# Seven products for a second quarter of the summed down blocks, product banks added up whole, and the norm sums moved into the second job

## The chip, the cores and the metric

One core of one Trainium2 chip runs the whole program in one launch. The metric is the device time in microseconds; three runs of the kernel before gave a median of 1203.43 (1203.41 to 1203.7). The profile is of one more execution. Engines go by their names in the profile: PE is TensorE, DVE VectorE, ACT ScalarE, POOL GpSimd, SP SyncE.

## The reference, cut to what matters

One decoder layer over 256 tokens of width 2048: three kinds of mixers, a cross-attention, then the MLP with a hidden width of 8192, and a final norm, all in fp32. The change touches mostly the MLP:

```python
u = jnp.einsum('bsd,df->bsf', rms_norm(x, g_mlp[l]), w_up[l])
x = x + jnp.einsum('bsf,fd->bsd', jnp.square(jax.nn.relu(u)), w_down[l])
return rms_norm(x, g_final)
```

and, with the norm sums, the factor of `rms_norm(x, g_cross[l])` before the cross-attention's queries and that of `rms_norm(x, g_mlp[l])` before `w_up`.

## The kernel before, in words

**Split weights.** Every fp32 operand is the sum of a rounded high part and the low rest, and a product is three matmuls: high by high, low by high, high by low. Weights arrive in 1 MB copies by SP, in four slots of `staged`. ACT makes a high *half* of 128 x 1024 from a slot (`split`, L433; in the down groups `down_high`, L719), DVE subtracts it from the weights for the low half (L813, `down_low`, L1133), and PE takes both. `w_high` and `w_low` hold four halves: ACT may fill half h once PE has done half h - 4 (`half_done`), DVE follows ACT (`high_ready`), PE follows DVE (`low_ready`), and SP may load a slot again when its low parts are made (`low_ready` too). Each engine takes its instructions in the order written; nothing overtakes.

**The MLP in quarters.** For each quarter of the hidden width, 16 up jobs (two halves each) make the hidden tiles: PE into one of four `bank`s, then ACT and DVE in turn: move, add, relu by the norm's factor, square, high and low part (`up`). In three of the quarters ("summed") the down product follows as two groups, for the left and the right 1024 output columns, into four `bank`s and four `extra`s of PSUM. The last quarter's down product runs in the transposed form of the up jobs, straight into `x`.

**A group before.** Its 16 hidden tiles are four units of four, each unit's weights two copies (`load_unit`, L313). Unit 0 is done by seven products of sums of 2 x 2 blocks (token halves, tile pairs, column halves): three products of blocks and of the token sums `part_s`, and four of sums of weights, which DVE makes in place (`sum_of_weights`, L1139, four a group). A *product half* (`s_half`, L1563) is six matmuls. Units 1 to 3 are done as they stand, in four *plain halves* of twelve matmuls each (`r_half`, L1543). The order on PE is S (three block products), unit 1, T (the four with sums of weights), unit 2, unit 3. `GROUP_HALVES` counts 20, as T's last half counts twice, so that the four slots stay in step.

Twelve `step`s of 512 columns on DVE (L1158) combine the product banks into `y` in each group; ACT moves one bank out for them (L742). The DVE writes them between low halves, by hand, in `down_group` (L1178), with the first lows of what comes next in `ahead`. `up_group` (L1115) makes the token sums of unit 0 in the first four up jobs.

**The hand-over.** A right group's first copies wait for lows 14 and 16 of the left group's 20; the next quarter's first up copies for the same places in the right group:

```python
load_unit(q, g, 0, SLOT_S[g], (last + H_B + 2, last + H_B + 4) if g else (at - 6, at - 4))
```

**The last quarter.** PE turns `y` by transposes between the up jobs (L1634) and DVE adds each turned tile to `x` (L1123).

**Norm sums.** POOL adds up the squares of `x`; PE sums them over partitions by a matmul with ones (`norm_sum`, L1350), for the x1 and x2 norms between the first and the second job of the stage; ACT turns the sum into the factor. After the x2 sums POOL clears `y` (L411), and DVE begins the MLP only when that is done:

```python
dve.wait_ge(factor_ready, N_X2 + 1)
dve.wait_ge(taken, BANKS + OUT_MLP)
dve.wait_ge(y_clear, 1)
```

## Time and profile before

| what | value |
|---|---|
| median of three runs | 1203.43 us |
| the profiled execution, and its span | 1203.42 us, 1201.6 us |
| PE busy | 1182.1 us (98%), 6776 matmuls |
| DVE, ACT, POOL busy | 853.1, 628.7, 177.8 us |
| PE's share of the chain that ended last | 93% |
| granted clock of PE, mean | 0.998 |

Matmuls are pipelined: one's duration is longer than the spacing from its start to the next start, and the spacing is what a matmul costs. A row of the timeline gives start, duration (of several merged ones where it says xN), engine, line, operation, tiles, shapes, and in brackets how long the engine was idle and what released it.

### The profile page before, as it was taken

To read this page: it belongs to the slowest core of one execution; us is meant where nothing else is said; L and a number is where in the kernel's file an instruction comes from. 1 tells how busy PE (TensorE), PEld (TensorE's weight loads), DVE (VectorE), ACT (ScalarE), POOL (GpSimd) and SP (SyncE) were. 2 spreads that over 40 slices of the span, in tenths; PEclk is the share of its full clock that TensorE was granted. 3 is DMA by queue.
4 is the path that set the end of the run, shared out by engine and by line. 5 is a ranking of instruction groups with operands and counts; after the bars stand their busy time and mean duration, and the time that the engine had idled before them with its cause. 6 is when DMAs were issued, how large, how long until landed. Compare 5 with 4: busy or idle time off the path is not lost.

```text
span 1201.6 us, 19272 instructions
## 1 busy us (share of the span) xinstructions
PE 1182.1 (98%) x6776; PEld 1035.6 (86%) x6776; DVE 853.1 (71%) x1149; ACT 628.7 (52%) x927; POOL 177.8 (15%) x177
## 2 busy tenths in 40 slices
PE   9999999999999999999999999999999999999996
PEld 7888899999989889888788888788888888888885
DVE  5758766786668867676887666877767787666554
ACT  6445455555645657555544555544655454555442
POOL 2907400030322404200000000000000000000341
PEclk9999999999999999999999999999999999999999
DMA  9674553443644543456456454547543746555531
GB/s 357 252 260 173 196 175 140 162 154 140 246 162 165 181 159 142 151 198 209 166 176 253 175 181 168 210 149 271 175 176 139 264 157 220 191 182 187 198 140 70
DMA packets 51455, 224.43 MB, mean 187 GB/s; under 512 B 3792, under 2 KB 4176, under 8 KB 31696
## 3 DMA queue, kind: packets, MB, share of 16 engines
q1 hardware_dynamic: 50688, 220.22, 50.8%
q10 hardware_dynamic: 720, 3.59, 0.8%
q8 instruction: 30, 0.49, 0.2%
q14 instruction: 17, 0.14, 0.0%
HBM read 221.69 MB, written 2.10 MB: 186 GB/s over the span
## 4 chain that ended last, share of the span: by engine, by line
PE 93%; DVE 3%; ACT 1%; issue 1%; POOL 1%; DMA 1%; SPq 0%; DVEq 0%; ACTq 0%; POOLq 0%
PE bank L1301 16%; PE bank L1298 16%; PE bank L1299 15%; PE extra L1557 6%; PE extra L1559 5%; PE extra L1558 5%; PE bank L1303 4%; PE bank L1305 4%; PE bank L1304 4%; PE bank L1344 3%; PE bank L1346 3%; PE bank L1345 3%; DVE w_low L813 1%; PE bank L1570 1%; PE bank L1571 1%
## 5 line engine op out<-in xcount | busy, mean ns | idle before, releaser
L813 DVE TENSOR_TENSOR w_low<-staged,w_high 128x1024 fp32r<-128x1024 f32 x311 | 390.0, 1269 | 145.5 <-ACT w_high L433 134.9
L433 ACT ACTIVATE w_high<-staged 128x1024 fp32r<-128x1024 f32 x304 | 314.6, 1053 | 189.8 <-PE bank L1301 81.2
L1299 PEld LDWEIGHTS bank<-part_a,w_low 128*128 128x128 f32 x1408 | 264.6, 188 | 61.4
L1298 PE MATMUL bank<-part_a,w_high 128*128 128x512 f32 x704 | 281.0, 399 | 0.0
L1301 PE MATMUL bank<-part_a,w_high 128*128 128x512 f32 x704 | 278.5, 396 | 0.0
L1299 PE MATMUL bank<-part_a,w_low 128*128 128x256 f32 x1408 | 276.8, 278 | 0.0
L719 ACT ACTIVATE w_high<-staged 128x1024 fp32r<-128x1024 f32 x114 | 118.9, 1058 | 108.9 <-PE extra L1559 92.0
L1133 DVE TENSOR_TENSOR w_low<-staged,w_high 128x1024 fp32r<-128x1024 f32 x114 | 137.4, 1221 | 33.8 <-ACT w_high L719 32.6
L361 POOL TENSOR_TENSOR squares<-x 128x256 f32<-128x256 f32 (+1 forms) x31 | 37.3, 1204 | 685.2 <-DVE x L1257 661.3
L1298 PEld LDWEIGHTS bank<-part_a,w_high 128*128 128x128 f32 x704 | 133.7, 190 | 0.6 <-DVE w_low L813 0.3
L1301 PEld LDWEIGHTS bank<-part_a,w_high 128*128 128x128 f32 x704 | 132.0, 187 | 0.0
L1557 PE MATMUL extra<-w_high,part_b 128*128 128x512 f32 x288 | 112.7, 391 | 3.2 <-DVE w_low L1133 2.2
L1559 PE MATMUL extra<-w_high,part_b 128*128 128x512 f32 x288 | 112.1, 389 | 0.0
L1558 PE MATMUL extra<-w_low,part_b 128*128 128x512 f32 x288 | 112.1, 389 | 0.0
L1303 PE MATMUL bank<-part_a,w_high 128*128 128x256 f32 x384 | 110.2, 287 | 0.1
L1305 PE MATMUL bank<-part_a,w_low 128*128 128x256 f32 x384 | 108.7, 283 | 0.0
L1304 PE MATMUL bank<-part_a,w_high 128*128 128x256 f32 x384 | 108.6, 283 | 0.0
L1098 DVE TENSOR_TENSOR part_b<-hidden,part_b 128x256 f32 (+1 forms) x64 | 27.2, 426 | 71.6 <-ACT part_b L701 71.6
L1303 PEld LDWEIGHTS bank<-part_a,w_high 128*128 128x128 f32 x384 | 73.7, 192 | 0.5 <-POOL part_a L375 0.4
L1304 PEld LDWEIGHTS bank<-part_a,w_high 128*128 128x128 f32 x384 | 73.6, 192 | 0.1
L1305 PEld LDWEIGHTS bank<-part_a,w_low 128*128 128x128 f32 x384 | 73.6, 192 | 0.0
L1557 PEld LDWEIGHTS extra<-w_high,part_b 128*128 128x128 f32 x288 | 54.0, 188 | 16.7 <-issue 5.1
(201 smaller groups left out, 1775.1 us busy)
## 6 DMA issues: line engine op xcount, KB each, us to landing
staged<-in_wup SPq DMA_DIRECT2D x64, 1024.0 KB, 4.8
staged<-in_wdown SPq DMA_DIRECT2D x64, 1024.0 KB, 5.0
staged<-in_wqk SPq DMA_DIRECT2D x32, 1024.0 KB, 4.8
staged<-in_wv SPq DMA_DIRECT2D x12, 1024.0 KB, 5.4
staged<-in_wbc SPq DMA_DIRECT2D x8, 1024.0 KB, 4.8
staged<-in_wmk SPq DMA_DIRECT2D x4, 1024.0 KB, 4.7
staged<-in_woa SPq DMA_DIRECT2D x4, 1024.0 KB, 4.8
staged<-in_wcq SPq DMA_DIRECT2D x4, 1024.0 KB, 4.8
```

The source lines that it names most:

```text
L433: nc.scalar.activation(w_high[:, job % 2, cols], staged[:, job % 4, cols], ACT.Copy).then_inc(high_ready, 1)
L813: tt(w_low[:, job % 2, cols], staged[:, job % 4, cols], f32(w_high[:, job % 2, cols]), ALU.subtract).then_inc(low_ready, 1)
L1133: tt(half_4d(w_low, h), src, f32(half_4d(w_high, h)), ALU.subtract).then_inc(low_ready, made)
L1298: mm(out[:, :], high, both, start=first, stop=False)
L1299: last = mm(out[:, 0:T], low, part[:, slot(kt), 0, :], start=False, stop=False)
L1301: last = mm(out[:, :], high, both, start=False, stop=last_tile)
L1303: mm(out[:, 0:T], high, part[:, slot(kt), 0, :], start=first, stop=False)
L1304: mm(out[:, 0:T], high, part[:, slot(kt), 1, :], start=False, stop=False)
L1305: last = mm(out[:, 0:T], low, part[:, slot(kt), 0, :], start=False, stop=last_tile)
L1557: mm(out[:, :], part_b[:, kt, 0, tokens], high, start=opens, stop=False)
L1558: mm(out[:, :], part_b[:, kt, 0, tokens], low, start=False, stop=False)
L1559: last = mm(out[:, :], part_b[:, kt, 1, tokens], high, start=False, stop=ends)
```

## The change

The unit 2 of a summed group is done by seven products as well, with units 1 and 3 plain. The order on PE becomes S1, unit 1 (four plain halves), T1, S2, unit 3's first two plain halves, T2, unit 3's last two. The products of units 0 and 2 accumulate in the same eight banks; at the group's end DVE adds the banks, two at a time (1024 columns), into eight running sums (`y`, now twice as large), and combines the sums once, in the last quarter's first eight up jobs, by six adds for each side. Token sums are made for two units. In the last quarter all transposes come in the second eight up jobs, and DVE adds two tiles at once. The last up job's plain half (unit 1's first) is made ahead of the hidden tile. Norm sums for x1 and x2 are issued in the middle of the second job's first half. POOL clears both halves of `y`, one after the other. Copies wait for other places. The diff, cut to its core:

```diff
-GROUP_HALVES = 20
-GROUP_STEPS = 12
+GROUP_HALVES = 24
+GROUP_STEPS = 4
-FREE_STEPS = 8
-H_SUMS, H_B, H_C = 7, 12, 16
+FREE_STEPS = 4
+H_S1, H_RA, H_T1, H_S2, H_RB, H_T2, H_RB_END = 0, 3, 7, 12, 15, 17, 22
...
-        SLOT_S, SLOT_RA, SLOT_RB, SLOT_RC = (0, 2), (2, 0), (2, 0), (0, 2)
+        SLOT_S1, SLOT_RA, SLOT_S2, SLOT_RB = (0, 2), (2, 0), (2, 0), (0, 2)
...
+                    for s, free in enumerate((-2, -2, H_RB + 2 - GROUP_HALVES, 0)):
+                        sp.wait_ge(low_ready, mlp(q)(2) + (H_MLP + free))
+                        sp.dma_start(staged[:, s, :], wup_in[q * 16 + s, :, :]).then_inc(landed[s], 16)
...
-                    load_unit(q, g, 0, SLOT_S[g], (last + H_B + 2, last + H_B + 4) if g else (at - 6, at - 4))
-                    load_unit(q, g, 1, SLOT_RA[g], (last + H_C + 2, at) if g else (at - 2, at))
-                    load_unit(q, g, 2, SLOT_RB[g], (at + 5, at + 7))
-                    load_unit(q, g, 3, SLOT_RC[g], (at + H_B, at + H_B))
-            load_up(3)
+                    load_unit(q, g, 0, SLOT_S1[g], (at - 2, at - 2) if g else (at - 6, at - 4))
+                    load_unit(q, g, 1, SLOT_RA[g], (at - GROUP_HALVES + H_RB + 2, at) if g else (at - 2, at))
+                    load_unit(q, g, 2, SLOT_S2[g], (at + H_RA + 2, at + H_RA + 4))
+                    load_unit(q, g, 3, SLOT_RB[g], (at + H_S2, at + H_S2))
...
-            nc.gpsimd.memset(y[:, :, :], 0.0).then_inc(y_clear, 1)
+            nc.gpsimd.memset(y[0], 0.0).then_inc(y_clear, 1)
+            nc.gpsimd.memset(y[1], 0.0).then_inc(y_clear, 1)
...
-                        r_tiles(q, 0, 3, SLOT_RA[0], 0, (0,))
+                        s_tiles(q, 0, H_S1, SLOT_S1[0], 0, (2,))
+                        r_tiles(q, 0, H_RA, SLOT_RA[0], 0, (0,))
+                        up(q, 3, s)
...
             def step(q, g, n):
...
+                pair = (banks_all, extras_all)[n // 2][:, n % 2 * 2:n % 2 * 2 + 2, :]
+                to = y[g][:, 2 * n:2 * n + 2, :]
+                dve.wait_ge(half_done, down_half(q, g) + (H_T2 + 1, H_T2 + 3, H_RB_END, GROUP_HALVES)[n])
+                tt(to, to, pair, ALU.add).then_inc(y_step, 1)
...
+                r_tile(q, g, H_RA + 3, ra, 3)
+                sum_of_weights(q, first, 2 * g, 3)
                 for n in range(4):
-                    s_sum(q, g, n)
...
+                    s_sum(q, g, H_T1, first, n)
+                s_tile(q, g, H_S2, second, 0)
+                s_tile(q, g, H_S2, second, 1)
+                s_tile(q, g, H_S2, second, 2)
+                sum_of_weights(q, second, 2 * g + 1, 0)
+                r_tile(q, g, H_RB, rb, 0)
+                sum_of_weights(q, second, 2 * g + 1, 1)
+                r_tile(q, g, H_RB + 1, rb, 1)
+                sum_of_weights(q, second, 2 * g + 1, 2)
+                s_sum(q, g, H_T2, second, 0)
+                sum_of_weights(q, second, 2 * g + 1, 3)
+                for n in range(1, 4):
+                    s_sum(q, g, H_T2, second, n)
+                r_tile(q, g, H_RB_END, rb, 2)
                 step(q, g, 0)
+                r_tile(q, g, H_RB_END + 1, rb, 3)
                 step(q, g, 1)
...
+                ahead(0)
                 step(q, g, 2)
+                ahead(1)
+                ahead(2)
                 step(q, g, 3)
...
                     if n < 3:
-                        s_tile(q, 1, n)
-                    else:
-                        sum_of_weights(q, 1, 0)
-                        r_tile(q, 1, 3, SLOT_RA[1], 0)
+                        s_tile(q, 1, H_S1, SLOT_S1[1], n)
+                    if n == 2:
+                        sum_of_weights(q, SLOT_S1[1], 2, 0)
+                    if n == 3:
+                        r_tile(q, 1, H_RA, SLOT_RA[1], 0)
...
-            dve.wait_ge(y_clear, 1)
+            dve.wait_ge(y_clear, 2)
...
+                    if between is not None and n == count // 2:
+                        norm_sum(between, extra[3])
...
+            def s_products(q, g, first, unit, opens):
+                s_half(q, g, first, bank[0], block_of(unit, 0, 0), opens, not opens)
+                if opens:
+                    pe.wait_ge(y_step, q * (2 * GROUP_STEPS) + (FREE_STEPS + g * GROUP_STEPS - 1))
+                s_half(q, g, first + 1, extra[0], block_of(unit, 1, 0), opens)
+                if opens:
+                    pe.wait_ge(y_step, q * (2 * GROUP_STEPS) + (FREE_STEPS + g * GROUP_STEPS))
+                pe.wait_ge(s_low, q * 4 + (unit + 2))
+                s_half(q, g, first + 2, extra[2], sum_of(unit, 3), opens)
...
+                s_products(q, g, H_S1, 0, True)
                 for n in range(4):
-                    r_half(q, g, 3, n, 1)
+                    r_half(q, g, H_RA + n, n, 1)
...
+                s_sum_products(q, g, H_T1, 0, True)
+                s_products(q, g, H_S2, 2, False)
+                for n in range(2):
+                    r_half(q, g, H_RB + n, n, 3)
+                s_sum_products(q, g, H_T2, 2, False)
+                for n in range(2, 4):
+                    r_half(q, g, H_RB_END + n - 2, n, 3)
```

## Rows read from the trace of the kernel before

**Rows 1.** The page's head: span, and busy time of PE, PEld, DVE, ACT, POOL.

```profile
span 1201.6 us, 19272 instructions
PE 1182.1 (98%) x6776; PEld 1035.6 (86%) x6776; DVE 853.1 (71%) x1149; ACT 628.7 (52%) x927; POOL 177.8 (15%) x177
```

**Rows 2.** Waits of PE: us in total, times, longest.

```profile
PE extra L1557 <- DVE w_low L1133: 2.2, 2, 1.1
PE extra L1353 <- POOL acc L370: 2.0, 2, 1.1
PE extra L1557 <- issue: 1.1, 1, 1.1
```

**Rows 3.** Window of one group: length; PE, PEld, DVE, ACT, POOL busy; clock; DMA.

```profile
617.50:659.70 42.20, 42.20 (x189) 34.83 (x188) 34.58 (x36) 20.53 (x20) 0.00 (x0) 1.00 0.61 225
```

**Rows 4.** Timeline of PE, a left group's block products and first plain half.

```profile
747.36 0.39 PE L1570 MATMUL bank<-w_high,part_b 128*128 128x512 f32 x1
...
751.22 0.39 PE L1572 MATMUL extra<-w_high,part_s 128*128 128x512 f32 x1
752.70 0.49 PE L1557 MATMUL extra<-w_high,part_b 128*128 128x512 f32 x1 [1.09 <-DVE w_low L1133]
```

**Rows 5.** Groups of instructions, costliest first: busy us, mean ns | idle before.

```profile
L1133 DVE TENSOR_TENSOR w_low<-staged,w_high 128x1024 fp32r<-128x1024 f32 x114 | 137.4, 1221 | 33.8 <-ACT w_high L719 32.6
L719 ACT ACTIVATE w_high<-staged 128x1024 fp32r<-128x1024 f32 x114 | 118.9, 1058 | 108.9 <-PE extra L1559 92.0 <-PE bank L1572 12.3 <-PE extra L1572 3.6
L1148 DVE TENSOR_TENSOR staged<-staged 128x1024 f32<-128x1024 f32 x24 | 29.2, 1218 | 0.0
L1176 DVE TENSOR_TENSOR values<-values,extra 128x512 f32<-128x512 f32 x24 | 16.5, 686 | 3.3 <-PE extra L1559 2.9
```

**Rows 6.** Timeline of DVE in a left group, unit 1 and T.

```profile
575.24 1.22 DVE L1148 TENSOR_TENSOR staged<-staged 128x1024 f32<-128x1024 f32 x1
576.37 1.22 DVE L1133 TENSOR_TENSOR w_low<-staged,w_high 128x1024 fp32r<-128x1024 f32 x1
...
590.12 1.23 DVE L1133 TENSOR_TENSOR w_low<-staged,w_high 128x1024 fp32r<-128x1024 f32 x1 [1.63 <-ACT w_high L719]
```

**Rows 7.** Timeline of PE and ACT, T's third half to unit 2's first.

```profile
591.41 0.39 PE L1570 MATMUL bank<-w_high,part_s 128*128 128x512 f32 x1
591.61 1.06 ACT L719 ACTIVATE w_high<-staged 128x1024 fp32r<-128x1024 f32 x1 [1.60 <-PE bank L1572]
...
594.14 0.40 PE L1557 MATMUL extra<-w_high,part_b 128*128 128x512 f32 x1
```

**Rows 8.** SP's issues (ns, times) in 591.4:592.5; landing there and in 633.5:634.5.

```profile
L317 SPq DMA_DIRECT2D staged<-in_wdown x2: 372/372/372, 591.5 to 592.1; - x2
...
DMA to landing us min/median/max: 5.8/6.9/7.9
...
DMA to landing us min/median/max: 5.0/6.1/7.1
```

**Rows 9.** Timeline of PE, the x1 norm's sum.

```profile
408.91 0.48 PE L1353 MATMUL extra<-acc,square 128*128 128x256 f32 x1 [0.88 <-POOL acc L370]
```

**Rows 10.** Timeline of POOL, DVE and PE behind the x2 norm's sum.

```profile
487.82 3.53 POOL L411 MEMSET values<- 128x4096 f32 x1
491.77 1.23 DVE L813 TENSOR_TENSOR w_low<-staged,w_high 128x1024 fp32r<-128x1024 f32 x1 [5.28 <-POOL values L411]
...
495.75 2.36 DVE L813 TENSOR_TENSOR w_low<-staged,w_high 128x1024 fp32r<-128x1024 f32 x2 [0.52 <-ACT w_high L433]
...
497.03 0.19 PEld L1298 LDWEIGHTS bank<-part_a,w_high 128*128 128x128 f32 x1 [0.33 <-DVE w_low L813]
```

**Rows 11.** Window of the last quarter's up jobs, columns as in group 3.

```profile
1010.00:1105.00 95.00, 95.00 (x559) 82.92 (x558) 64.01 (x97) 50.64 (x81) 0.00 (x0) 1.00 0.50 178
```

**Rows 12.** Timeline of PE and a window, both behind the last matmuls.

```profile
1191.81 0.70 PE L1652 MATMUL extra<-squares,square 128*128 128x256 f32 x2 [0.98 <-ACT squares L798]
...
1195.00:1200.00 5.00, 0.00 (x0) 0.00 (x0) 3.27 (x3) 0.00 (x0) 0.00 (x0) 0.62 0.90 351
```

More of the change, by code:

```diff
@@ L1158, in step @@
             def step(q, g, n):
-                left, right = (slice((2 * g + col) * 512, (2 * g + col + 1) * 512) for col in range(2))
-                y11, y12, y21, y22 = y[:, 0, left], y[:, 0, right], y[:, 1, left], y[:, 1, right]
-                u, v = common[:, 0, :], common[:, 1, :]
-                to, one, two = ((y11, y11, u), (u, u, bank[2][:, :]), (v, u, bank[3][:, :]),
-                                (u, u, bank[1][:, :]), (y22, y22, bank[1][:, :]), (y21, y21, v),
-                                (y12, y12, u), (y22, y22, v), (y11, y11, extra[0][:, :]),
-                                (y21, y21, extra[2][:, :]), (y12, y12, extra[1][:, :]),
-                                (y22, y22, extra[3][:, :]))[n]
@@ L1306, in half_job, with job_of @@
                 return last
-            def job_of(off, job, n_out, part, ready=None, wide=True, slot=lambda kt: kt):
+            def job_of(off, job, n_out, part, ready=None, wide=True, slot=lambda kt: kt, between=None):
                 pe.wait_ge(taken, off(1) + (n_out + 1))
@@ L1317, in job_of @@
                     half_job(off, job, half, bank[job % 4], part, 8 * half, wide=wide,
-                             slot=slot, waits=waits).then_inc(half_done, 1)
+                             slot=slot, waits=waits, between=None if half else between).then_inc(half_done, 1)
             def short_jobs(job, n_out, part, at, waits={}):
@@ L1552, in r_half @@
                     for t in range(QT):
-                        out = extra[2 * t + n // 2]
+                        out = extra[2 * (n // 2) + t]
                         tokens = slice(t * P, (t + 1) * P)
                         opens = unit == 1 and n % 2 == 0 and k == 0 and t == 1
-                        ends = unit == 3 and n % 2 == 1 and k == 1
+                        ends = unit == 3 and n % 2 == 1 and k == 1 and (n, t) != (1, 1)
                         mm(out[:, :], part_b[:, kt, 0, tokens], high, start=opens, stop=False)
@@ L1560, in r_half, with s_half @@
                 last.then_inc(half_done, 1)
-            def s_half(q, g, h, out, tiles, ends=False, opens=True, done_by=1):
+            def s_half(q, g, h, out, tiles, opens=False, ends=False, done_by=1):
                 pe.wait_ge(low_ready, down_half(q, g) + (h + 1))
```

327 lines of the change are left out of this document (160 added, 167 removed).

## The prediction

> **What bounds the kernel now.** First the page's head: TensorE is busy 98% of the span, VectorE 71% [rows 1], so the time is TensorE's work plus its waits. The view of waits shows how little that is: its three largest entries come to 5.3 us, 3.3 of them in three waits of the first plain half of a left group; two of them name the low weights, one stands as "issue" at the same matmul [rows 2]. The window of one whole group shows the reserve of the others: 42.2 us without a pause of TensorE, VectorE busy 34.6 and ScalarE 20.5 [rows 3]. The reader is to see two things: matmuls taken out of a summed group are worth their full spacing, and VectorE has only 7.6 us a group to give.
>
> **Matmuls removed.** Within the products the spacing is (751.22 - 747.36)/17 = 0.227 us [rows 4]; a product half (6 matmuls) takes 1.36 us, a plain half (12) 2.72. A group had 7 product and 12 plain halves, 186 matmuls, 42.2 us [rows 3]; now 14 and 8, 180 matmuls, 40.9 us. Six groups times 6 matmuls: **-8.2 us**.
>
> **The first plain half.** 751.22 to 752.70 is 1.48 where 0.23 would do [rows 4]; the low half came late because VectorE and ScalarE finished the last hidden tile first. The change puts that half ahead of the tile. The second plain half then follows the tile; its low part is ready within 0.2 us of its turn. Three quarters at 1.25, less 0.1: **-3.4** (-3.8 to -3.2).
>
> **VectorE's bill for a group.** One 1024-wide subtraction or sum of weights takes 1.22 us [rows 5] and starts 1.135 after the one before (575.24, 576.37) [rows 6]. Now 22 lows, 8 weight sums and 4 steps: 34 x 1.135 = 38.6 of TensorE's 40.9. A wide step from PSUM does not occur before; two 512-wide ones take 1.37 [rows 5], a 1024-wide one from SBUF 1.22; I take 1.2 (1.1 to 1.4), nearest in width. ScalarE has 22 halves of 1.06 [rows 5], 23 us: not the bound. So VectorE still fits on average, but hardly, and its queue is in order; what counts is where it has to stand still.
>
> **Wait 1, the plain half behind the second block products (six groups).** Count from the start of T1. Its last low half ends 0.06 us before T1's second half does (590.12 + 1.23 against 591.41) [rows 6, 7], at 2.66. Only then may SyncE copy the last weights; the row of the same place before shows issue at 591.5, 0.15 later, and landing in 5.8 [rows 8], in the right group 5.0 [rows 8]. ScalarE's 1.06, VectorE's 1.23 and 0.2 between them follow: the plain half can start at 10.3 to 11.1. TensorE is there after 4 + 3 product halves, at 9.5. VectorE's order alone gives the low end too: T1 ends at 5.44, the last block product's low at most 2.53 later (the chain 591.41, 591.61, 594.14 takes 2.73 up to the matmul [rows 7], of which 0.2 go off), then a weight sum and this low: 10.3. Cost 0.8 to 1.6, taken 1.2: **+7.2** (+4.8 to +9.6). Before, the same pair of copies fed the last plain unit, and another plain unit ran between issue and use.
>
> **Wait 2, from the left group to the right (three times).** Call the start of that plain half W. VectorE goes on with sum, low, sum, low, sum, low, low, low: the last T2 low ends at W + 9.0. TensorE, with 4 plain and 4 product halves, leaves the group at W + 16.3. The right group's first weights go into the slots of the second products, so both copies wait for that last T2 low; before, they went out with six and four plain halves of the group still to come. The first block product needs both. Two copies issued back to back: the second lands 0.6 + 7.9 = 8.5 after the first issue, in the other pair 0.6 + 7.1 = 7.7 [rows 8]; a third copy follows them in SyncE's queue and is due later. With 0.15 and 2.5 behind, the first product starts at W + 19.4 to 20.2, 3.1 to 3.9 late. VectorE stands at its low meanwhile, and behind it are queued a step, two block lows, a weight sum and the last step: 5 x 1.135. The third product's bank waits for that last step: W + 25.1 to 25.9 instead of W + 16.3 + 2.7. Loss 6.1 to 6.9, taken 6.5: **+19.5** (+18.3 to +20.7).
>
> **Wait 3, from the right group to the next quarter (three times).** The next quarter's first two copies wait for the same low. First landing 5.0 to 5.8 after issue, then 2.5: W + 16.7 to 17.5 against 16.3. Taken 0.9 (0.4 to 1.3): **+2.7**. The second up job (16 matmuls of 512 and 16 of 256 columns, 5.6 us) comes that much later and its copy 2.7 later: hidden.
>
> **Norm sums.** For x1, TensorE waits 0.88 us [rows 9]; half a half-job later the sum is there: **-0.9**. The factor comes some 0.5 us later; ScalarE and VectorE have more than a job until their next half is due, so it costs nothing. For x2 the same wait goes, but it isn't what sets the next half-job: VectorE waits 5.28 us for GpSimd's clearing of 4096 columns, 3.53 us from 487.82, and the chain from there ends with the low half at 495.75 that TensorE takes at 497.03 [rows 10]. Now GpSimd clears twice as much, ahead of the same signal: everything in that chain 3.5 later, **+3.5** (+3.2 to +3.7).
>
> **Moved at no cost.** Token sums of the third job group repeat, on VectorE and ScalarE, what the first group does without a wait of TensorE [rows 2]. In the last quarter, 12 combining adds (under 10 us by [rows 5]) replace most of the 16 adds; VectorE has 31 of 95 us free there [rows 11], and the transposes are as many. Wider PSUM tensors, renamed memory: nothing.
>
> **Sum.** -8.2 - 3.4 - 0.9 + 3.5 + 7.2 + 19.5 + 2.7 = +20.4. The profiled execution has 1203.42 us, 1.8 around its span of 1201.6 [rows 1], the median 1203.43, so they may be taken as one: **1223.8 us**. With all low ends +14.5 (1218), with all high ends +25.7 (1229).
>
> **Rivals.** *The clock falls in the new pauses.* After TensorE's last matmuls, at 1192.5, the granted clock of 1195 to 1200 reads 0.62, a mixture of 2.4 and 1.2 GHz; inside the kernel it reads 1.00 [rows 3, 11], pauses of 1.1 us notwithstanding [rows 2, 12]. The pause of wait 2 (3.1 to 3.9 us) and that behind the x2 sum lie between (some 3.7: the first low half now ends at 491.77 + 1.23 + 3.5 = 496.5; TensorE, which began the second half of that job at 497.03 after 0.3 of waiting, is at its first half 2.8 + 1.1 earlier, 492.8). Each fall costs from nothing (products wait for VectorE anyway) to one plain half at half speed, 2.7: four places, up to +10.9, around 1230, at most 1240. The Trainium skill (TensorE: Matmul & The Clock Gate, "HAM oscillation — how this bites in real kernels") warns of just such waits for copies: the clock goes down in the pause and work after it starts slow. By that rule it is this rival, by the rows either can be.
>
> *The copies are in time, VectorE's order is not.* Then the waits shrink: ten entries of VectorE follow W + 9.0 up to the last step, which ends at W + 20.4, and wait 2 is 1.5; wait 1 is 0.8, wait 3 nothing: 1223.8 - 15.0 - 2.4 - 2.7 = 1203.7, no change. It needs both landings within about 5 us of the T2 low; the pairs took 7.7 and 8.5 [rows 8].
>
> *Faster: VectorE stays ahead of the hand-over.* Place: the right group's third product, the mechanism being a queue that has its last step done before it is due. It decides from the point where that step ends within 2.7 us of the last plain half; then the copies were in time as well and waits 1 to 3 are gone: 1203.4 - 12.5 + 3.5 = 1194.4. For it speak the 7.6 us of reserve [rows 3], against it that this bill leaves 2.3. The intended saving is also short of itself in the x2 sum, which doesn't save its wait, in every case.
>
> **How the numbers follow.** Forecast as summed 0.60, with falls of the clock 0.25, no change 0.07, faster 0.08. The time is that of the first, 1223.8. The range 1212 to 1238 takes in the first two with the ends of their terms and some room below for copies that land earlier than any seen; it leaves out 0.15. A measurement can tell about 0.2%, 2.4 us, from no change: faster 0.08, same 0.07, slower 0.85.
>
> **What would show it.** Right: 180 matmuls a group; three pauses of TensorE over 3 us at the right group's first product, released by a low half that waits for a copy, and a further one of some 2 us at the third; some 1 us at the plain half behind the second block products, six times; no wait at the first plain half of a quarter; VectorE's wait for GpSimd near 8.8 us. Wrong: copies of the right group issued before the last T2 low, or TensorE without pauses there; a granted clock under 1.00 in mid-span would put the second case in place of the first.

## The result, and the profile after

The changed kernel takes **1221.2 us** (median of four runs, 1218.8 to 1222.0), beside 1203.5 for the kernel before on the same chip: ratio 1.0143, 95% interval 1.0126 to 1.0161, so slower by 17.7 us. The forecast was 1223.8 (1212 to 1238), with slower at 0.85. The profiled run is the fastest of the four, 1218.81 us; its own difference to the profiled run before is 15.4 us, and the terms below are measured against that.

The page's head, beside [rows 1]:

```profile
span 1217.0 us, 18901 instructions
...
PE 1183.4 (97%) x6740; PEld 1031.9 (85%) x6740; DVE 894.8 (74%) x1177; ACT 646.5 (53%) x945; POOL 183.6 (15%) x178
```

36 matmuls fewer, as counted, and yet TensorE's busy time rose by 1.3 us: some of its matmuls now run with the lower clock (below). The waits that stand out (us in total, times, longest), beside [rows 2]:

```profile
ACT w_high L735 <- DMA staged<-in_wdown: 25.9, 9, 6.2
...
DVE w_low L826 <- POOL y_right L426: 8.7, 1, 8.7
PE banks L1599 <- DVE w_low L1146: 8.3, 3, 2.9
...
PE banks L1329 <- DVE w_low L826: 4.2, 2, 3.8
...
PE extras L1586 <- DVE w_low L1146: 4.0, 6, 0.8
...
PE extras L1599 <- DVE values L1174: 3.0, 3, 1.3
```

TensorE's are the places that the forecast named. `banks L1599` with three waits of 2.9 is the right group's first product, `extras L1599` its third, `extras L1586` with six waits the plain half behind the second block products, and `banks L1329` the first up job behind the x2 norm's sum, at a pause that VectorE's 8.7 us wait for GpSimd sets (its 3.8; the other 0.4 is the first up job of the second quarter). The entry of three waits of [rows 2] at the first plain half is gone. TensorE in the first left group and at its hand-over (the timeline: start, duration; in brackets idle time and releaser):

```profile
599.47 0.39 PE L1601 MATMUL extras<-w_high,part_s 128*128 128x512 f32 x1
600.43 0.50 PE L1586 MATMUL extras<-w_high,part_b 128*128 128x512 f32 x1 [0.57 <-DVE w_low L1146]
...
616.72 0.39 PE L1588 MATMUL extras<-w_high,part_b 128*128 128x512 f32 x1
619.82 0.70 PE L1599 MATMUL banks<-w_high,part_b 128*128 128x512 f32 x1 [2.71 <-DVE w_low L1146]
620.32 0.63 PE L1600 MATMUL banks<-w_low,part_b 128*128 128x512 f32 x1
620.75 0.63 PE L1601 MATMUL banks<-w_high,part_b 128*128 128x512 f32 x1
...
625.40 0.50 PE L1599 MATMUL extras<-w_high,part_s 128*128 128x512 f32 x1 [1.01 <-DVE values L1174]
...
626.89 0.39 PE L1586 MATMUL extras<-w_high,part_b 128*128 128x512 f32 x1
```

The plain half starts 0.96 behind the matmul before it, where 0.23 would do. The right group's first product starts 3.10 behind the left group's last matmul, its third at 625.40 instead of 616.72 + 0.23 + 12 x 0.227 = 619.67: 5.7 us lost. VectorE's timeline shows what it waited for, and ScalarE's one row of the stretch:

```profile
605.97 3.49 DVE L1146 TENSOR_TENSOR w_low<-staged,w_high 128x1024 fp32r<-128x1024 f32 x3
...
613.46 1.22 DVE L1174 TENSOR_TENSOR values<-values,banks 128x1024 f32<-128x1024 f32 x1
618.45 1.23 DVE L1146 TENSOR_TENSOR w_low<-staged,w_high 128x1024 fp32r<-128x1024 f32 x1 [3.77 <-ACT w_high L735]
619.59 1.22 DVE L1174 TENSOR_TENSOR values<-values,extras 128x1024 f32<-128x1024 f32 x1
620.72 2.35 DVE L1146 TENSOR_TENSOR w_low<-staged,w_high 128x1024 fp32r<-128x1024 f32 x2
622.99 1.22 DVE L1160 TENSOR_TENSOR staged<-staged 128x1024 f32<-128x1024 f32 x1
624.13 1.22 DVE L1174 TENSOR_TENSOR values<-values,extras 128x1024 f32<-128x1024 f32 x1
```

```profile
617.36 3.90 ACT L735 ACTIVATE w_high<-staged 128x1024 fp32r<-128x1024 f32 x4 [5.98 <-DMA staged<-in_wdown]
```

The last low half of T2 ends at 605.97 + 3.49 = 609.46. The copies go out then; ScalarE waits 5.98 us for the second of them, VectorE stands 3.77 us at the low half behind it, and the last running sum (624.13), for which the third product waits, is sixth in the queue from there. SyncE's issues at that moment, and how long after its own issue each copy landed:

```profile
L327 SPq DMA_DIRECT2D staged<-in_wdown x3: 368/505/513, 609.5 to 610.5; - x3
...
DMA to landing us min/median/max: 5.0/7.3/9.4
```

Three copies issued within 1.0 us: the first lands after 5.0 us, the second after 7.3, the third after 9.4. Last, the granted clock of TensorE in two windows around the hand-over (columns as in [rows 3]):

```profile
616.00:621.00 5.00, 2.29 (x8) 1.58 (x8) 2.55 (x3) 3.64 (x4) 0.00 (x0) 0.89 1.05 387
621.00:626.00 5.00, 3.99 (x13) 2.79 (x13) 5.00 (x5) 2.37 (x3) 0.00 (x0) 0.77 0.19 68
```

It fell behind the pause, and the matmuls at 620.32 and 620.75 above are 0.43 apart, not 0.227: the lower of the two levels, 1.2 GHz. The trace shows such falls at 497.0, 619.9, 800.8 and 978.3 us, the four places that the rival of the clock had named, and nowhere else before the end.

### The profile page after: what moved, and what is told of

Read it like the earlier page. It is cut to its first block, busy times and chain, and to the rows that moved or that the text cites. A ratio compares the mean times of both kernels' runs of the same rounds, so it can differ in the third digit from the quotient of the medians.

```text
span 1217.0 us, 18901 instructions
## 1 busy us (share of the span) xinstructions
PE 1183.4 (97%) x6740; PEld 1031.9 (85%) x6740; DVE 894.8 (74%) x1177; ACT 646.5 (53%) x945; POOL 183.6 (15%) x178
## 3 DMA queue, kind: packets, MB, share of 16 engines
q10 hardware_dynamic: 720, 3.59, 0.8%
## 4 chain that ended last, share of the span: by engine, by line
PE 83%; DVE 7%; DMA 4%; issue 3%; ACT 2%; POOL 1%; SPq 0%; DVEq 0%; ACTq 0%; POOLq 0%
PE banks L1329 15%; PE banks L1332 15%; PE banks L1330 15%; PE banks L1334 4%; PE banks L1336 4%; PE banks L1335 4%; PE banks L1375 3%; PE banks L1377 3%; PE banks L1376 3%; DMA staged<-in_wdown 3%; PE extras L1586 2%; PE extras L1588 2%; PE extras L1587 2%; DVE w_low L1146 2%; DVE staged L1160 1%
## 5 line engine op out<-in xcount | busy, mean ns | idle before, releaser
L826 DVE TENSOR_TENSOR w_low<-staged,w_high 128x1024 fp32r<-128x1024 f32 x311 | 389.3, 1267 | 140.4 <-ACT w_high L448 127.3
L1330 PEld LDWEIGHTS banks<-part_a,w_low 128*128 128x128 f32 x1408 | 265.4, 188 | 61.9
L1329 PE MATMUL banks<-part_a,w_high 128*128 128x512 f32 x704 | 281.1, 399 | 4.2 <-DVE w_low L826 4.2
L1332 PE MATMUL banks<-part_a,w_high 128*128 128x512 f32 x704 | 279.0, 396 | 0.0
L1330 PE MATMUL banks<-part_a,w_low 128*128 128x256 f32 x1408 | 277.5, 278 | 0.0
L1146 DVE TENSOR_TENSOR w_low<-staged,w_high 128x1024 fp32r<-128x1024 f32 x132 | 158.7, 1221 | 38.6 <-ACT w_high L735 36.8
L1329 PEld LDWEIGHTS banks<-part_a,w_high 128*128 128x128 f32 x704 | 133.9, 190 | 5.5 <-issue 4.1
L1332 PEld LDWEIGHTS banks<-part_a,w_high 128*128 128x128 f32 x704 | 132.4, 188 | 0.0
L1334 PE MATMUL banks<-part_a,w_high 128*128 128x256 f32 x384 | 110.1, 287 | 0.1
L1336 PE MATMUL banks<-part_a,w_low 128*128 128x256 f32 x384 | 108.7, 283 | 0.0
L1335 PE MATMUL banks<-part_a,w_high 128*128 128x256 f32 x384 | 108.6, 283 | 0.0
L1586 PE MATMUL extras<-w_high,part_b 128*128 128x512 f32 x192 | 75.4, 393 | 4.0 <-DVE w_low L1146 4.0
L1588 PE MATMUL extras<-w_high,part_b 128*128 128x512 f32 x192 | 74.8, 390 | 0.0
L1587 PE MATMUL extras<-w_low,part_b 128*128 128x512 f32 x192 | 74.8, 389 | 0.0
L1334 PEld LDWEIGHTS banks<-part_a,w_high 128*128 128x128 f32 x384 | 73.7, 192 | 0.5 <-POOL part_a L389 0.4
L1335 PEld LDWEIGHTS banks<-part_a,w_high 128*128 128x128 f32 x384 | 73.6, 192 | 0.1
L1336 PEld LDWEIGHTS banks<-part_a,w_low 128*128 128x128 f32 x384 | 73.6, 192 | 0.0
L712 ACT ACTIVATE hidden<-spare 128x256 f32<-128x256 f32 x64 | 26.8, 418 | 86.6 <-DVE spare L1107 86.6
L1111 DVE TENSOR_TENSOR part_b<-hidden,part_b 128x256 fp32r<-128x256 f32 x64 | 27.2, 426 | 61.4 <-ACT part_b L714 61.4
```

The costliest lines, as they stand in the source:

```text
L826: tt(w_low[:, job % 2, cols], staged[:, job % 4, cols], f32(w_high[:, job % 2, cols]), ALU.subtract).then_inc(low_ready, 1)
L1146: tt(half_4d(w_low, h), src, f32(half_4d(w_high, h)), ALU.subtract).then_inc(low_ready, made)
L1329: mm(out[:, :], high, both, start=first, stop=False)
L1330: last = mm(out[:, 0:T], low, part[:, slot(kt), 0, :], start=False, stop=False)
L1332: last = mm(out[:, :], high, both, start=False, stop=last_tile)
L1334: mm(out[:, 0:T], high, part[:, slot(kt), 0, :], start=first, stop=False)
```

## Experiments

The ratio of each run is to the kernel before on the same chip, with its 95% interval. The kernel before had medians of 1203.36 to 1203.55 in these comparisons.

### VectorE waits later for the clearing

```diff
-            dve.wait_ge(y_clear, 2)
             dve.sem_inc(y_step, FREE_STEPS)
...
+                dve.wait_ge(y_clear, 2)
                 down_group(q, 0, next_group(q))
```

> VectorE waits for GpSimd's clearing just before the first running sums are added to instead of before the first up job; nothing else. Theory (the x2 term: the doubled clearing sets the first low half of the last job group): the 4.2 us pause at the first up job is gone, together with the fall of the clock behind it, so 1221.2 - 3.9 = 1217.3 us (1216.3 to 1218.0); the four hand-overs and the waits behind the second block products stay as they are. Rival (the pause comes from the norm sum that moved, not from the clearing): no change, 1221.2.

Measured 1215.46 us, ratio 1.0097 (1.0080 to 1.0113): 5.8 us less than the change. The rival is out, and the gain is larger than expected, beyond the range given. By TensorE's timeline the first up quarter (487.19 to the first product of the left group) shrinks from 87.97 us to 82.84, by 5.13. What the clearing sets stands in VectorE's timeline of the change, its first two low halves behind the wait:

```profile
494.12 1.22 DVE L826 TENSOR_TENSOR w_low<-staged,w_high 128x1024 fp32r<-128x1024 f32 x1 [8.75 <-POOL y_right L426]
...
498.02 2.36 DVE L826 TENSOR_TENSOR w_low<-staged,w_high 128x1024 fp32r<-128x1024 f32 x2 [0.52 <-ACT w_high L448]
```

In the run with the late wait they start at 489.48 and 493.39, 4.64 and 4.63 earlier. In the change TensorE paused 4.16 - 0.23 = 3.93 us for the first of them, then took 3.98 us for that half-job instead of 2.78, as the clock had fallen, and began the next at 499.48. But the second low half would not have let it begin before 499.30 in any case (in the run with the late wait TensorE follows it by 1.28, 494.67 against 493.39). So 4.6 of the 5.13 are VectorE's late chain, and the fall of the clock cost about 0.5 in the end, 0.2 here and 0.3 in the next half-job.

The profiled runs lie only 3.2 us apart (1215.61 and 1218.81): at two of the three hand-overs to the next quarter the first up job starts 1.40 and 1.18 us late in this run, in the change 0.58 at one.

The run also had, by chance, a hand-over without a fall of the clock, its third. Windows of the second and the third, in the same position (columns as before):

```profile
792.00:797.00 5.00, 2.16 (x8) 1.05 (x6) 3.04 (x3) 3.90 (x4) 0.00 (x0) 0.97 1.05 388
797.00:802.00 5.00, 3.86 (x11) 2.68 (x11) 5.00 (x6) 2.12 (x2) 0.00 (x0) 0.69 0.09 32
972.00:977.00 5.00, 2.25 (x9) 1.25 (x8) 2.86 (x3) 3.90 (x4) 0.00 (x0) 1.00 1.05 387
977.00:982.00 5.00, 2.59 (x11) 1.76 (x11) 5.00 (x5) 2.11 (x2) 0.00 (x0) 1.00 0.15 54
```

At 0.97 and 0.69 in one, 1.00 in the other, the way from the left group's last matmul to the right group's first plain half is 10.47 us and 10.35. TensorE was merely busy longer (3.86 against 2.59 us in the later window) in the same time.

### Other places for the copies

Each unit's two copies go into slots that come free at different times, and a product waits for the copy that has its blocks:

```diff
-        SLOT_S1, SLOT_RA, SLOT_S2, SLOT_RB = (0, 2), (2, 0), (2, 0), (0, 2)
+        SLOT_S1, SLOT_RA, SLOT_S2, SLOT_RB = ((0, 1), (1, 3)), ((2, 3), (2, 0)), ((2, 3), (2, 0)), ((1, 0), (3, 1))
...
-                    for s, free in enumerate((-2, -2, H_RB + 2 - GROUP_HALVES, 0)):
+                    for s, free in ((3, H_RB + 2 - GROUP_HALVES), (0, H_T2 + 3 - GROUP_HALVES), (2, -2), (1, 0)):
...
-                    load_unit(q, g, 0, SLOT_S1[g], (at - 2, at - 2) if g else (at - 6, at - 4))
-                    load_unit(q, g, 1, SLOT_RA[g], (at - GROUP_HALVES + H_RB + 2, at) if g else (at - 2, at))
+                    load_unit(q, g, 0, SLOT_S1[g], (at - GROUP_HALVES + H_RB + 2, at - GROUP_HALVES + H_T2 + 3) if g else (at - 6, at - 4))
+                    load_unit(q, g, 1, SLOT_RA[g], (at - 2, at))
...
-                    load_unit(q, g, 3, SLOT_RB[g], (at + H_S2, at + H_S2))
+                    load_unit(q, g, 3, SLOT_RB[g], (at + H_T1 + 3, at + H_S2))
...
-                    if n == 0:
-                        arrived(q, slot, use)
-                        arrived(q, slot + 1, use)
-                    down_high(q, g, first + n, by_pair(slot + (n == 2), n > 0))
+                    if n != 1:
+                        arrived(q, slot[n == 2], use)
+                    down_high(q, g, first + n, by_pair(slot[n == 2], n > 0))
```

> The change's order of VectorE is kept; only the places of the staged weights are dealt out otherwise, so that a unit's two copies go into slots that come free at different times, and a product waits only for the copy that holds its blocks. The right group's first copy goes out after the second plain half behind the second block products, its second after the third low of T2. Theory (wait 2 is mostly the copies, the rest VectorE's order): the pause at the right group's first product goes, the one at its third stays, 1.9 to 2.1 us; wait 1 stays at 0.7 to 0.9, because a sum of weights stands in front of that low half until 1.2 us after the copy has landed; wait 3 goes. 1221.2 - 11.7 = 1209.5 us (1208 to 1211.5). Rival (the copies are in time, VectorE's order sets it all): within 2 us of 1221.2. Rival (the copies are all of it): 1221.2 - 17.7 - 4.9 - 0.3 = 1198.

Measured 1207.55 us, ratio 1.0033 (1.0020 to 1.0045): 13.7 us less than the change, 2.0 more than expected and 0.5 beyond the range. TensorE in the left group and at the hand-over:

```profile
600.82 0.50 PE L1585 MATMUL extras<-w_high,part_b 128*128 128x512 f32 x1 [0.55 <-DVE w_low L1145]
...
621.88 0.50 PE L1598 MATMUL extras<-w_high,part_s 128*128 128x512 f32 x1 [1.69 <-DVE values L1173]
```

The pause at the first product and all falls of the clock but the one behind the clearing are gone; the third product is late by 2.08 - 0.23 = 1.85 us, close to the 1.9 to 2.1 worked out for VectorE's order alone, and the plain half behind the second block products is as late as ever. Both rivals are out. A down part of a quarter takes 85.54 to 85.66 us instead of 89.94 to 90.02, so 4.4 us less where 3.9 was expected.

### VectorE's order alone

```diff
-                sum_of_weights(q, second, 2 * g + 1, 0)
                 r_tile(q, g, H_RB, rb, 0)
-                sum_of_weights(q, second, 2 * g + 1, 1)
+                sum_of_weights(q, second, 2 * g + 1, 0)
                 r_tile(q, g, H_RB + 1, rb, 1)
-                sum_of_weights(q, second, 2 * g + 1, 2)
+                sum_of_weights(q, second, 2 * g + 1, 1)
                 s_sum(q, g, H_T2, second, 0)
+                sum_of_weights(q, second, 2 * g + 1, 2)
+                s_sum(q, g, H_T2, second, 1)
                 sum_of_weights(q, second, 2 * g + 1, 3)
-                for n in range(1, 4):
+                for n in range(2, 4):
                     s_sum(q, g, H_T2, second, n)
...
                 ahead(1)
-                ahead(2)
                 step(q, g, 3)
+                ahead(2)
                 ahead(3)
...
-                    if n == 2:
-                        sum_of_weights(q, SLOT_S1[1], 2, 0)
                     if n == 3:
                         r_tile(q, 1, H_RA, SLOT_RA[1], 0)
+                        sum_of_weights(q, SLOT_S1[1], 2, 0)
```

> The copies are kept as in the change; VectorE takes the low half of the plain half behind the second block products ahead of the first sum of weights, the sums one place later, and the last running sum ahead of the third block product's low half. Theory: alone it gives nothing. At wait 1 the copy's landing then sets the low half 0.1 us earlier than the sum of weights did; at wait 2 the copies still set the first product, and what the last sum of a group gains is lost again in T2, whose third low half comes 0.4 to 0.8 us late. 1221.2 us (1219 to 1224). Rival (VectorE's order sets the waits): 1221.2 less the 4.9 of wait 1 and some 4 at the third product, 1212.

Measured 1225.92 us, ratio 1.0181 (1.0164 to 1.0197): 4.7 us *more* than the change, outside the range given. TensorE's timeline, and VectorE's row in front of the first of the two:

```profile
600.79 0.49 PE L1586 MATMUL extras<-w_high,part_b 128*128 128x512 f32 x1 [0.48 <-DVE w_low L1146]
...
609.88 0.50 PE L1599 MATMUL banks<-w_high,part_s 128*128 128x512 f32 x1 [0.61 <-DVE w_low L1146]
```

```profile
599.51 1.23 DVE L1146 TENSOR_TENSOR w_low<-staged,w_high 128x1024 fp32r<-128x1024 f32 x1 [0.97 <-ACT w_high L735]
```

The step on wait 1 held: 0.87 instead of 0.96, and VectorE now stands 0.97 us idle in front of that low half, which waits for ScalarE and so for the copy. What failed is the step "lost again": I had taken T2's delay as absorbed in wait 2. It is 0.77 us here (609.88 less 0.23 behind its predecessor at 608.88) and 0.70 to 0.78 in all six groups, 4.4 together, and it moves the last low of T2, and with it the copies, so the pauses behind it stay or grow. Between the profiled runs (1228.29, the slowest of four, and 1218.81, the fastest) T2 takes 6.35 to 6.42 us instead of 5.45 to 5.50, 5.5 in all, and the first up jobs of the next quarters start 1.57, 1.13 and 0.51 late, 2.6 more than in the change; these are most of the 9.5 us. The rival, with a gain of 9, is out.

### The three together

The edits above in one kernel, with no other change.

> The three edits together. Theory: wait 1 goes altogether, though neither edit alone moves it (two bounds that lie 0.1 us apart), and wait 2 keeps only what VectorE's queue costs, some 0.8 a quarter; T2 loses 0.4 a group. 1221.2 - 3.9 - 17.7 + 2.4 - 0.3 - 4.9 + 2.4 = 1199.2 us (1195 to 1204), so level with the kernel before or some 4 us below it. Rival (the waits are the price of running sums whatever the order): 1205 to 1210, the sum of the gains of the three alone or less.

Measured **1196.93 us**, ratio 0.9942 (0.9925 to 0.9958): below the kernel before. The gains of the three alone add to 5.8 + 13.7 - 4.7 = 14.8; together they give 24.3. Wait 1, which neither edit moved, is gone in all six groups; no fall of the clock is left before the end. What is left of TensorE's pauses in the first left group and behind it:

```profile
603.66 0.50 PE L1598 MATMUL banks<-w_high,part_s 128*128 128x512 f32 x1 [0.42 <-DVE w_low L1145]
...
615.38 0.47 PE L1598 MATMUL extras<-w_high,part_s 128*128 128x512 f32 x1 [0.46 <-DVE w_low L1145]
```

That is 0.5 to 0.6 us in each T2 and 0.5 to 0.6 at each third product, both behind low halves of VectorE.

### The sums of weights in another order

As the three together, and the four sums from B22 - B12 on (the same four numbers up to rounding), the first of them ahead of the second block products' low halves. T's products and the running sums follow that order, and two up copies of the next quarter change places:

```diff
-                to, left, right = ((b11, b12, b11), (b12, b22, b12), (b22, b22, b11), (b21, b21, b22))[n]
-                tt(to, left, right, ALU.subtract).then_inc(weight_made, 1)
+                to, left, right = ((b12, b22, b12), (b11, b12, b11), (b22, b22, b11), (b21, b21, b11))[n]
+                tt(to, left, right, ALU.add if n == 1 else ALU.subtract).then_inc(weight_made, 1)
...
+                dve.wait_ge(landed[second[1]], q * 128 + 16 * (JOB_MLP // 4 + 4 + 2 * g + 1 + 1))
+                sum_of_weights(q, second, 2 * g + 1, 0)
                 s_tile(q, g, H_S2, second, 0)
...
-                s_half(q, g, first, bank[1], sum_of(unit, 0), opens, not opens)
-                s_half(q, g, first + 1, bank[3], sum_of(unit, 2), opens, not opens)
-                s_half(q, g, first + 2, bank[2], sum_of(unit, 1), opens, not opens)
+                s_half(q, g, first, bank[3], sum_of(unit, 2), opens, not opens)
+                s_half(q, g, first + 1, bank[2], sum_of(unit, 1), opens, not opens)
+                s_half(q, g, first + 2, bank[1], sum_of(unit, 0), opens, not opens)
...
+                step(q, g, 1)
                 r_tile(q, g, H_RB_END, rb, 2)
                 step(q, g, 0)
                 r_tile(q, g, H_RB_END + 1, rb, 3)
-                step(q, g, 1)
```

> All three edits of the earlier run, and the sums of weights worked out in another order: B22 - B12 first, which needs no low half before it and fits into VectorE's 1.4 us pause ahead of the second block products; then B11 added to it, then the other two from that; T's products follow in the same order, each bank with its own running sum. Theory (the 0.5 us in each T2 and 0.6 us at each right group's third product that are left are VectorE's queue, 12 entries from the first block product's low half to the third of T2, one too many): both go, 1196.9 - 3.0 - 1.8 = 1192.1 us (1190.5 to 1194). Rival (they are the landing of a copy): 1196.9.

Measured **1191.95 us**, ratio 0.9905 (0.9890 to 0.9920), 11.6 us below the kernel before and the best of all. The page's head, then the one wait of its matmuls in the groups that the waits show, then VectorE's timeline at the second block products:

```profile
span 1189.8 us, 18902 instructions
...
PE 1174.0 (99%) x6740; PEld 1028.2 (86%) x6740; DVE 894.7 (75%) x1177; ACT 646.3 (54%) x945; POOL 181.5 (15%) x178
```

```profile
PE extras L1584 <- DVE w_low L1145: 1.0, 6, 0.2
```

```profile
587.55 1.22 DVE L1157 TENSOR_TENSOR staged<-staged 128x1024 f32<-128x1024 f32 x1
589.00 5.08 DVE L1145 TENSOR_TENSOR w_low<-staged,w_high 128x1024 fp32r<-128x1024 f32 x4 [0.23 <-ACT w_high L735]
```

The sum at 587.55 stands where VectorE had 1.36 us idle; T2 and the third product start without a pause, the right group's first plain half 4.31 to 4.39 us behind the left group's last matmul (the spacing alone makes 18 x 0.227 + 0.23 = 4.3; 10.2 to 10.5 in the change). What remains is 0.3 us at the third plain half of each group's last unit (0.54 to 0.57 from start to start). A pause of 0.91 us at one next quarter's first up job, in the three together (660.79, behind an up copy), is gone too; whether the order, the moved copies or chance removed it is not shown.

### The norm sums and the clearing in the kernel before

Three runs of the kernel *before* with one part each: the two norm sums moved as in the change (its `between`); the same, with the wait for the clearing moved too; and the kernel before with its clearing doubled:

```diff
             nc.gpsimd.memset(y[:, :, :], 0.0).then_inc(y_clear, 1)
+            pool.wait_ge(y_clear, 1)
+            nc.gpsimd.memset(y[:, :, :], 0.0).then_inc(y_clear, 1)
...
-            dve.wait_ge(y_clear, 1)
+            dve.wait_ge(y_clear, 2)
```

> The kernel before with the two norm sums moved into the second job, and nothing else of the change. Theory (the forecast's: x1's wait goes; for x2 the clearing sets the next low half and the move saves nothing there): 1203.55 - 1.1 = 1202.45 us (1202.1 to 1202.8), with VectorE's wait for GpSimd some 5.3 us as before. Rival (both moves save their wait): 1203.55 - 2.4 = 1201.1.

> As the run beside it, and VectorE waits for the clearing only before the first down group. Theory: the clearing was what hid the x2 gain; 1203.55 - 1.1 - 1.3 = 1201.1 us (1200.7 to 1201.6), the 1.3 being what the first up quarter of the run with the late wait took less than that of the kernel before (487.94 to 572.39 against 486.92 to 570.03). Rival (the clearing bound nothing before the change): 1202.45, the same as the run beside it.

> The kernel before with its 4096 columns cleared twice ahead of the same signal. Theory (the term of the forecast, and the clock's fall on top of it): the chain behind the clearing moves by 3.5 us and the first up job behind the pause runs with the lower clock, 1.2 us: 1203.55 + 4.7 = 1208.3 us (1207.6 to 1208.8). Rival (the pause alone): 1207.1. Rival (GpSimd's clearing is covered): 1203.6.

Measured 1202.55 us (ratio 0.9991, 0.9982 to 1.0000), 1201.28 (0.9980, 0.9971 to 0.9989) and 1207.50 (1.0032, 1.0020 to 1.0044). In the first the wait behind the clearing lives on (the waits), in front of TensorE's next half (its timeline):

```profile
DVE w_low L813 <- POOL values L411: 5.3, 1, 5.3
```

```profile
495.98 0.50 PE L1300 MATMUL bank<-part_a,w_high 128*128 128x512 f32 x1 [0.87 <-DVE w_low L813]
```

From the last matmul of the first up job to the first product of the left group it takes 86.00 us, as before (85.98): x2's gain is nil, as forecast, and the 1.0 us are x1's. With the wait moved it takes 84.82. So the clearing had cost the kernel before 1.2 us, and it was this that hid the x2 gain. Doubled, it costs 4.0 more, less than the 4.7 expected and just under its range; the rival of the pause alone (1207.1) comes nearer. VectorE's first two low halves behind the clearing, and TensorE's pause:

```profile
495.36 1.23 DVE L815 TENSOR_TENSOR w_low<-staged,w_high 128x1024 fp32r<-128x1024 f32 x1 [8.85 <-POOL values L413]
...
499.33 2.36 DVE L815 TENSOR_TENSOR w_low<-staged,w_high 128x1024 fp32r<-128x1024 f32 x2 [0.52 <-ACT w_high L435]
```

```profile
496.73 0.64 PE L1300 MATMUL bank<-part_a,w_high 128*128 128x512 f32 x1 [2.50 <-DVE w_low L815]
```

The low halves start 3.59 and 3.58 later than in [rows 10], as the forecast has it for a doubled clearing. The pause is 2.67 (2.90 from start to start), and the half-job behind it runs at the lower clock; but the next one had waited 0.33 for its low half already [rows 10], and that is now 3.58 later. Of the 4.0, the lower clock added only the 0.4 beyond that.

### Work that keeps the clock up

Twelve matmuls into a free bank at the hand-over; they compute nothing that is used.

```diff
+                if g == 1:
+                    pe.wait_ge(y_step, steps - 2)
+                    for n in range(12):
+                        mm(bank[3][:, :], part_b[:, 0, 0, 0:P], part_b[:, 0, :, :].rearrange("p a n -> p (a n)"),
+                           start=True, stop=True)
                 pe.wait_ge(y_step, steps - 3)
```

> The change with 12 matmuls of 512 columns (2.7 us) into a bank that is free, put on TensorE between the left group's last plain half and the right group's first product, where it pauses for 2.9 us; they compute nothing that is used. Theory (the falls of the clock at the three hand-overs are hidden, since the products behind them wait for VectorE): the granted clock stays at 1.00 there, the right group's third product starts as late as before, 8.7 us behind the last matmul of the left group, and the time is that of the change within 1 us, 1220.2 to 1222.2. Rival (each fall costs what it cost behind the clearing, 1.2 to 1.6 us): 1221.2 less 3.6 to 4.8, 1216.4 to 1217.6.

Measured 1221.46 us, ratio 1.0150 (1.0133 to 1.0167), within 0.3 us of the change. The edit did less than meant: in the second and third quarters the clock fell all the same, at 805.6 and 986.5, but only *behind* the right group's third product. In the first it stayed up; two windows there:

```profile
616.00:621.00 5.00, 5.00 (x22) 3.55 (x20) 2.93 (x3) 3.91 (x4) 0.00 (x0) 1.00 1.05 387
621.00:626.00 5.00, 2.63 (x11) 1.89 (x11) 5.00 (x5) 2.12 (x2) 0.00 (x0) 1.00 0.12 43
```

Beside the change's 0.89 and 0.77 TensorE now has the full clock, and is idle for nearly half of the second window instead. From the left group's last matmul to the right group's first plain half it takes 10.19 us; in the change, with the fall, 10.17. In the other two quarters the fall came when the plain halves were due. Windows from the first of the four plain halves to T1, first and second quarter:

```profile
626.53:637.43 10.90, 10.90 (x50) 9.01 (x48) 9.87 (x9) 4.25 (x4) 0.00 (x0) 1.00 0.57 192
805.87:818.23 12.36, 12.36 (x50) 10.07 (x48) 9.79 (x9) 4.24 (x4) 0.00 (x0) 0.87 0.49 170
```

The four halves take 1.5 us longer (12.49 us, 1.6 longer, in the third quarter). So the equal total is no test by itself: the edit moved two falls to where they cost something, and its profiled run (1220.98) is 2.2 above the change's. What rules the rival out is the one hand-over here that kept the clock, and the one in the run with the late wait: neither was shorter by more than 0.1 us. (The 1.2 to 1.6 of the expectation had put the whole rest behind the clearing down to the clock; there it was 0.4 to 0.5.)

### Only the copy that is needed

```diff
-                    if n == 0:
-                        arrived(q, slot, use)
-                        arrived(q, slot + 1, use)
+                    if n != 1:
+                        arrived(q, slot + (n == 2), use)
```

> The change, but the first two block products wait only for the copy that holds their blocks and the third for the second copy; slots, issues and orders stay. Theory: the low half in front of which VectorE's queue stands gets its data with the first landing, 2.7 us earlier, and all that is queued behind it up to the last running sum moves by as much: the pause at the right group's first product goes, the third product starts 2.8 us earlier; three times 2.8, 1221.2 - 8.4 = 1212.8 us (1211.5 to 1214.5). Rival (the third product waits for the second copy, so only the first two come earlier): within 2 us of 1221.2.

Measured 1214.04 us, ratio 1.0083 (1.0066 to 1.0100): 7.2 us less than the change, in the range, 1.2 short of the sum. VectorE's low half goes at 616.01 instead of 618.45, and the third product follows from it (timelines of VectorE and TensorE):

```profile
616.01 1.22 DVE L1145 TENSOR_TENSOR w_low<-staged,w_high 128x1024 fp32r<-128x1024 f32 x1 [1.13 <-ACT w_high L735]
...
621.69 1.21 DVE L1173 TENSOR_TENSOR values<-values,extras 128x1024 f32<-128x1024 f32 x1
```

```profile
622.96 0.50 PE L1598 MATMUL extras<-w_high,part_s 128*128 128x512 f32 x1 [1.68 <-DVE values L1173]
```

The last running sum is at 621.69 (624.13 in the change), as there five entries behind that low half: how late the third product is hangs on when VectorE gets past it. In the first and third quarters the way to the right group's first plain half is 7.5 and 7.6 us, 2.6 and 2.7 shorter than in the change; in the second 8.4, and there alone the clock fell, at 801.0, behind the start of the third product. The four plain halves behind it take 11.73 us there, 10.88 and 10.90 in the others. So this fall cost 0.8 and another 0.8, some 1.6 us, since the matmuls behind it were due.

## Why the forecast was right, step by step

| term | forecast, us | profiled run of the change, us |
|---|---|---|
| matmuls removed | -8.2 | 6740 instead of 6776, as counted |
| first plain half of a left group | -3.4 | -3.7 (1.45, 1.48 and 1.48 from start to start before, now no pause) |
| x1's norm sum | -0.9 | -1.1 (start of the second query job, 415.70 to 414.59) |
| x2's norm sum and the clearing | +3.5 | +3.9 (last matmul of the first up job to the first product, 85.98 to 89.86) |
| wait 1, six times | +7.2 | +4.9 (0.73 to 0.95 each) |
| wait 2, three times | +19.5 | +17.7 (5.7, 6.1, 5.9) |
| wait 3, three times | +2.7 | +0.6 (once) |
| sum | +20.4 | +14.1, of a difference of 15.4 |

The three measured waits are spacings in TensorE's timeline, less what the matmuls need. The remaining 1.3 us is spread over gaps too small to be put down to one cause. The median of the four runs is another 2.4 us above the profiled one, and no trace shows where.

**Wait 2** was right in its mechanism, and each mark lies at the low end of its range or within 0.1 us of it: counted from W, the last T2 low ends at 9.0 (forecast 9.0), the first product starts at 19.4 (19.4 to 20.2), the third at 25.0 (25.1 to 25.9). The term was mis-sized by the landing of the second copy, 7.7 us behind the first issue, the lower of the two bounds taken from [rows 8]. The runs with other places and with a single copy show the cause: take the copies out of it and 1.85 us of VectorE's order are left, near the 1.5 that the rival had worked out for that case.

**Wait 1** had two bounds, the copy (10.3 to 11.1) and VectorE's order (10.3), and was taken from the middle of the first. The copies landed after 5.0 us, the low end, so the two meet: the low half could start at 599.0 by the copy (landed 597.85, 1.06 for ScalarE) and started at 599.16 by the order. That is why neither edit alone moved it and both together removed it.

**Wait 3** was sized by the pair's landing as well; in two of three quarters of the profiled run nothing of it was seen. Where the same hand-over stands unchanged in other runs it comes out at 1.40 and 1.18 us (late wait) or 1.20 and 1.50 (only the copy that is needed), and at nothing in the third quarter: its size varies from run to run, about the forecast's 0.4 to 1.3.

**x2** was right in its mechanism. Counted from the last matmul of the first up job (486.41 before, 485.30 in the change), VectorE's two low halves behind the clearing come 3.46 and 3.38 us later than in [rows 10], the term's 3.5. That x2's norm sum gains nothing is what the runs on the kernel before show. The 0.4 to 0.5 above that is the fall of the clock, which the sum left at nothing.

**The rival of the clock** (0.25) came true in its condition, at every place it named: by the forecast's own sign, a clock under 1.00 in mid-span, this is the case that came about. It did not come true in its price: 0.4 to 0.5 us behind the clearing, where the next low half was late as well, and at most 0.3 at the three hand-overs, where products wait for VectorE. Its lower end, "nothing (products wait for VectorE anyway)", is what the runs show there. The Trainium skill (TensorE: Matmul & The Clock Gate, "HAM oscillation — how this bites in real kernels") counts half of the time at the lower clock as lost. For the hand-over of the windows shown that would be (0.11 + 0.23) x 5 = 1.7 us, an estimate by that page; the trace agrees with the page that the fall comes behind such a wait, and at the hand-overs not with that price. Where the matmuls behind a fall were due, they lost 1.5 to 1.6 us in the last two experiments.

**Slower, and not by the idea.** The case "faster" of the forecast named a place and a point: the last running sum must end within 2.7 us of the last plain half. The kernel with the sums in another order meets it, and lands at 1191.95. The forecast's own terms without the three waits and with the clearing out of the way give 1203.5 - 8.2 - 3.4 - 1.1 - 1.2 = 1189.6 (with x1 and the clearing as measured); six times 0.3 makes 1191.4. So the matmuls saved are worth what was counted; the change lost them, and 17.7 us more, to where its copies go, to the order of VectorE's queue and to the clearing that its first up job waits for.

## What to carry to other kernels

When work is taken off the engine that bounds and put on one with an in-order queue, lay out that queue entry by entry over the stretch where it is densest, with the moment each entry's input is there: a reserve on average (2.3 us a group here) said nothing about the 12 entries that have to fit between two products' low halves. Where a wait has two bounds that lie close, no single edit will show either; try them together before dropping one. A staging slot that is filled for the next stage should be one that comes free early, and a consumer should wait for the one copy it needs: three 1 MB copies issued at once cost the last of them 4.4 us more than the first.

## What was not expected of the hardware

A fall of TensorE's clock has no fixed price: 1.5 to 1.6 us where the matmuls behind it were due, 0.4 to 0.5 where the next low half was late as well, nothing measurable where the products waited for VectorE anyway. Nor did the same pause always bring one: the third hand-over with the late wait paused 3.14 us from start to start and kept the clock, others of 3.10 lost it.

The kernels in which the clock falls vary more from run to run: the change 1218.8 to 1222.0, the kernel before 1203.1 to 1204.5 over 23 runs. But the best kernel, which has no fall before its end, also spans 1191.4 to 1192.9, so this stays open.

A running sum of 1024 columns read from PSUM takes 1.22 us, as long as a subtraction that reads SBUF alone, and the next entry starts 1.13 behind it: at this width it made no difference here where the operand lies.
